# The first weight unit in token halves of 256 and 288, run between the transposes of x

**Profiler page.** One profiled execution on the slowest core, in us unless ns is written; L12 is line 12 of the kernel. 1 busy time (PEld: TensorE's weight loads), 2 busy tenths in 40 slices (PEclk: granted clock), 3 DMA queues, 4 the chain that ended last, 5 costly groups with the idle time before them and its releaser, 6 DMA issues.

```text
span 942.4 us, 17750 instructions
## 1 busy us (share of the span) xinstructions
PE 922.2 (98%) x7273; PEld 917.0 (97%) x7273; DVE 512.6 (54%) x923; ACT 259.4 (28%) x378; POOL 62.9 (7%) x64
## 2 busy tenths in 40 slices
PE   6999999999998999999999999999999999999995
PEld 6999999999998999999999999999999999999995
DVE  4567777666566333355578655555533355555452
ACT  7333332223233333222211211222212122112331
POOL 0000010000004000000024200000000000000330
PEclk8999999999999999999999999999999999999998
DMA  9221232221222222222222222222223422221312
GB/s 282 94 73 63 90 96 90 86 73 64 89 89 70 72 85 88 90 89 89 89 90 90 90 90 90 89 89 67 67 84 116 134 82 80 78 65 48 90 48 95
DMA packets 90230, 83.50 MB, mean 89 GB/s; under 512 B 1612, under 2 KB 88756, under 8 KB 90196
## 3 DMA queue, kind: packets, MB, share of 16 engines
q1 hardware_dynamic: 90196, 83.03, 28.0%
HBM read 80.65 MB, written 2.38 MB: 88 GB/s over the span
## 4 chain that ended last, share of the span: by engine, by line
PE 97%; DMA 1%; issue 0%; SPq 0%; DVE 0%; ACT 0%; ACTq 0%; DVEq 0%
PE ps_main L425 32%; PE ps_main L423 31%; PE ps_main L424 31%; DMA tok<-in_x_prompt_dram 1%; PE ps_g L544 1%; PE ps_g L455 0%; PE ps_t L455 0%; PE ps_g L545 0%; PE ps_g L464 0%; PE ps_t L529 0%; PE ps_t L448 0%; SPq L325 0%; PE ps_main L630 0%; ACT tok L808 0%; ACTq L109 0%
## 5 line engine op out<-in xcount | busy, mean ns | idle before, releaser
L423 PE MATMUL ps_main<-act_hi,w_hi 128*128 128x272 f32 x2336 | 676.5, 290 | 3.2 <-DVE sig L861 3.2
L425 PE MATMUL ps_main<-act_hi,w_lo 128*128 128x272 f32 x2336 | 677.5, 290 | 0.0
L424 PE MATMUL ps_main<-act_lo,w_hi 128*128 128x272 f32 x2336 | 672.8, 288 | 0.0
L423 PEld LDWEIGHTS ps_main<-act_hi,w_hi 128*128 128x128 f32 x2336 | 440.8, 189 | 4.3 <-DVE sig L861 3.4
L424 PEld LDWEIGHTS ps_main<-act_lo,w_hi 128*128 128x128 f32 x2336 | 441.4, 189 | 0.2 <-issue 0.2
L425 PEld LDWEIGHTS ps_main<-act_hi,w_lo 128*128 128x128 f32 x2336 | 440.1, 188 | 0.0
L645 ACT CAST w_hi<-w_raw 128x2048 fp32r<-128x2048 f32 x50 | 95.3, 1906 | 283.6 <-PE ps_main L425 283.5
L848 DVE TENSOR_TENSOR w_lo<-w_raw,w_hi 128x2048 fp32r<-128x2048 f32 x50 | 128.0, 2559 | 48.2 <-ACT w_hi L645 48.0
L650 ACT ACTIVATE w_hi<-w_raw,g_cols 128x256 fp32r<-128x256 f32 x224 | 92.5, 496 | 97.8 <-PE ps_main L425 97.4
L854 DVE SCALAR_TENSOR_TENSOR w_lo<-w_raw,g_cols,w_hi 128x256 fp32r<-128x256 f32 x224 | 91.4, 480 | 47.6 <-ACT w_hi L650 47.3
L1153 DVE TENSOR_TENSOR gate_sb<-ps_main,r_all 128x544 f32<-128x544 f32 x22 | 16.0, 725 | 73.6 <-PE ps_main L425 73.3
(11 more groups left out here) (151 smaller groups left out, 364.2 us busy)
## 6 DMA issues: line engine op xcount, KB each, us to landing
w_raw<-in_w_in_dram SPq DMA_DIRECT2D x27, 1024.0 KB, 5.1
w_raw<-in_w_gate_dram SPq DMA_DIRECT2D x11, 1024.0 KB, 5.3
w_raw<-in_w_up_dram SPq DMA_DIRECT2D x11, 1024.0 KB, 5.3
w_raw<-in_w_down_dram SPq DMA_DIRECT2D x8, 768.0 KB, 4.7
w_raw<-in_w_down_dram SPq DMA_DIRECT2D x8, 640.0 KB, 4.3
w_raw<-in_w_pa_dram SPq DMA_DIRECT2D x4, 1024.0 KB, 4.9
w_raw<-in_w_pb_dram SPq DMA_DIRECT2D x4, 1024.0 KB, 5.0
w_raw<-in_w_o_dram SPq DMA_DIRECT2D x4, 1024.0 KB, 5.0
```

The costliest lines, as they stand in the source:

```text
L423: pe.matmul(out, whi, xhi, start=(k == 0), stop=False)
L424: pe.matmul(out, whi, xlo, start=False, stop=False)
L425: last = pe.matmul(out, wlo, xhi, start=False, stop=(k == blocks - 1))
```

**Starting point.**

| | before |
|---|---|
| time, median of 3 runs | 945.96 us (945.57 to 948.23) |
| time of the profiled execution | 944.17 us |
| its span | 942.4 us |
| PE busy | 922.2 us, 98% |
| DVE busy | 512.6 us, 54% |
| ACT busy | 259.4 us, 28% |
| PE's share of the chain that ended last | 97% |
| PE idle on DMA of x (two waits) | 5.1 us |

**Task.**

```python
def trunk(x, ...):                       # D_MODEL 1024, one layer; 512 prompt + 32 sample tokens
    for l in range(DEPTH):
        xn = rmsnorm(x, norm_mix[l])     # x * rsqrt(mean(x*x) + eps) * g
        z = xn @ w_in                    # columns: u_A | v_A | B | C | h | gate_A | gate_B
        u = gelu(u_A); v = layernorm(gelu(v_A))
        a = u * spatial_gate(v, w_s, b_s)
        bconv = B * causal_depthwise_conv3(C * h)
        m = sigmoid(gate_A) * (a @ w_pa) + sigmoid(gate_B) * (bconv @ w_pb)
        x = x + m @ w_o
        x = x + swiglu(rmsnorm(x, norm_ffn[l]))
    return rmsnorm(x, norm_final), ...   # and the conv states and v rows of the sample group
```

**Patch.** The two halves of the first unit alone become 256 tokens (chunks 0 and 1) and 288 tokens. Chunk 2 of x is loaded behind the first weights. The first unit's split is signalled after each of its eight k-blocks, and both its parts are split ahead of chunk 2. TensorE does: chunks 0 and 1 turned; four k-blocks of the first tile's first half; chunk 2 turned; the other four k-blocks; chunks 3 and 4 turned; the first half of tile 1; then both second halves. The squares of chunks 1 to 4 on ScalarE stay behind the copy of chunk 4, and the spread stays in the middle of the last half tile. The PSUM of the turned chunks is laid out anew, and the reading of the first unit's tiles is done in two instructions for its unequal halves (`take_first`).

```diff
+        x_last_chunk = ps_main[:, 1, 1, 0:KD * NS].rearrange("p (m n) -> p m n", n=NS)
+        x_blocks = [ps_blocks[0], ps_blocks[1], ps_blocks[0], ps_blocks[1], x_last_chunk]
...
             load_x(0)
             load_x(1)
-            load_x(2)
             for n, done in ((0, raw_loaded[0]), (1, first_loaded)):
...
+            load_x(2)
             load_x(3)
...
-            sp.wait_ge(first_lo, 2)
+            sp.wait_ge(first_lo, KD)
...
+            def turn_x(c, taken=0):
+                pe.wait_ge(x_loaded[c], 16)
+                wait(pe, x_ready, taken)
+                turn_blocks(x_blocks[c], tok[:, c, :], ROWS[c]).then_inc(x_turned, 1)
+
+            def first_tiles(i, h, blocks, stage=None):
+                a, b = (0, FRONT) if h == 0 else (FRONT, N)
+                out = ps_main[:, i, h, 0:b - a]
+                for k in blocks:
+                    if stage is not None:
+                        pe.wait_ge(first_lo, k + 1)
...
+                    pe.matmul(out, whi, xhi, start=(k == 0), stop=False)
+                    pe.matmul(out, whi, xlo, start=False, stop=False)
+                    last = pe.matmul(out, wlo, xhi, start=False, stop=(k == KD - 1))
...
-            for c in range(CH + 1):
-                pe.wait_ge(x_loaded[c], 16)
-                if c >= 3:
-                    pe.wait_ge(x_ready, c - 2)
-                turn_blocks(x_blocks[c], tok[:, c, :], ROWS[c]).then_inc(x_turned, 1)
-            product_half(pv, 0, 0, 0, 0, KD, XN, 2 * P, first_rows)
+            turn_x(0)
+            turn_x(1)
+            pe.wait_ge(x_ready, 2)
+            first_tiles(0, 0, range(KD // 2), stage=0)
+            turn_x(2, taken=1)
+            first_tiles(0, 0, range(KD // 2, KD), stage=1)
+            turn_x(3, taken=2)
+            turn_x(4)
+            first_tiles(1, 0, range(KD))
             pe.wait_ge(x_ready, CH + 1)
-            product_half(pv, 0, 0, 0, 1, KD, XN, 2 * P)
-            product_half(pv, 0, 0, 1, 0, KD, XN, 2 * P)
+            first_tiles(0, 1, range(KD)).then_inc(tile_half, 2)
+            first_tiles(1, 1, range(KD // 2))
             spread(r_diag_x, x_diag, CH + 1, rx_spread)
-            product_half(pv, 0, 0, 1, 1, KD, XN, 2 * P)
+            first_tiles(1, 1, range(KD // 2, KD)).then_inc(tile_half, 2)
...
-                hi_times_norm(0, range(n * KD // 2, (n + 1) * KD // 2)).then_inc(first_hi, 1)
+                for k in range(n * KD // 2, (n + 1) * KD // 2):
+                    hi_times_norm(0, range(k, k + 1)).then_inc(first_hi, 1)
...
             take_x(1)
             first_unit(0, raw_loaded[0])
+            first_unit(1, first_loaded)
             take_x(2)
-            first_unit(1, first_loaded)
             take_x(3)
...
+            def take_first(i, out, r):
+                done(ph["v"], 0, 0, i)
+                dve.tensor_tensor(out[:, 0:FRONT], ps_main[:, i, 0, 0:FRONT], r[:, 0:FRONT], ALU.mult)
+                dve.tensor_tensor(out[:, FRONT:N], ps_main[:, i, 1, 0:N - FRONT], r[:, FRONT:N],
+                                  ALU.mult).then_inc(dve_out[i], 2)
...
             def first_unit(n):
-                dve.wait_ge(first_hi, n + 1)
-                lo_times_norm(0, range(n * KD // 2, (n + 1) * KD // 2)).then_inc(first_lo, 1)
+                for k in range(n * KD // 2, (n + 1) * KD // 2):
+                    dve.wait_ge(first_hi, k + 1)
+                    lo_times_norm(0, range(k, k + 1)).then_inc(first_lo, 1)
...
             first_unit(0)
+            first_unit(1)
             take_x(2)
-            first_unit(1)
             take_x(3)
```

More of the change, by code:

```diff
@@ L105, in trunk_kernel @@
     H1P = NP - HALF
+    FRONT = 2 * P
     ph = make_phases()
@@ L199, in trunk_kernel @@
         ps_blocks = [t[:].rearrange("p b (m n) -> p (b m) n", n=P) for t in ps_misc]
-        first_pair = ps_main[:, 0, :, :].rearrange("p b (m n) -> p (b m) n", n=P)
-        x_blocks = [ps_blocks[0], ps_blocks[1], first_pair, ps_blocks[0], ps_blocks[1]]
+        x_last_chunk = ps_main[:, 1, 1, 0:KD * NS].rearrange("p (m n) -> p m n", n=NS)
+        x_blocks = [ps_blocks[0], ps_blocks[1], ps_blocks[0], ps_blocks[1], x_last_chunk]
         def sem(name):
@@ L228, in trunk_kernel @@
         stats_set = sem("stats_set")
+        ones_ready = sem("ones_ready")
         consts_ready = sem("consts_ready")
@@ L465, in spread @@
                 last.then_inc(done, 1)
-            pe.wait_ge(consts_ready, 2)
+            pv = ph["v"]
+            def turn_x(c, taken=0):
[8 more added lines that the diff above has]
+                        pe.wait_ge(first_lo, k + 1)
+                    at = k * 2 * P + i * P
+                    whi, wlo = w_hi[:, 0, at:at + P], w_lo[:, 0, at:at + P]
+                    xhi, xlo = act_hi[:, XN + k, a:b], act_lo[:, XN + k, a:b]
+                    pe.matmul(out, whi, xhi, start=(k == 0), stop=False)
+                    pe.matmul(out, whi, xlo, start=False, stop=False)
+                    last = pe.matmul(out, wlo, xhi, start=False, stop=(k == KD - 1))
+                return last
@@ L469, in _ @@
+            pe.wait_ge(ones_ready, 1)
+            pe.wait_ge(consts_ready, 1)
             pe.wait_ge(g1_loaded, 16)
             pe.transpose(ps_main[:, 1, 0, 0:KD], g1_rows[:, :], ident[0:KD, 0:KD]).then_inc(g1_turned, 1)
-            for c in range(CH + 1):
-                pe.wait_ge(x_loaded[c], 16)
-                if c >= 3:
-                    pe.wait_ge(x_ready, c - 2)
-                turn_blocks(x_blocks[c], tok[:, c, :], ROWS[c]).then_inc(x_turned, 1)
-            pv = ph["v"]
-            pe.wait_ge(x_ready, 3)
@@ L481, in first_rows @@
-            def first_rows(k, h):
-                if k % (KD // 2) == 0:
-                    pe.wait_ge(first_lo, k // (KD // 2) + 1)
-            product_half(pv, 0, 0, 0, 0, KD, XN, 2 * P, first_rows)
+            turn_x(0)
[7 more added lines that the diff above has]
+            first_tiles(1, 0, range(KD))
@@ L930, in _ @@
                     dve.wait_ge(v_turned, t - 1)
-                take_times_r(p, 0, s, i, gelu_v[:, i, :], r_x)
+                if s:
+                    take_times_r(p, 0, s, i, gelu_v[:, i, :], r_x)
+                else:
+                    take_first(i, gelu_v[:, i, :], r_x)
                 if t:
@@ L1251, in _ @@
         def _(pool):
+            pool.memset(ones[:], 1.0).then_inc(ones_ready, 1)
             pool.memset(sumsq[:], 1.0).then_inc(stats_set, 1)
@@ L1256, in _ @@
             pool.memset(ident[:], 0.0).then_inc(zero_set, 1)
-            pool.memset(ones[:], 1.0).then_inc(consts_ready, 1)
             pool.wait_ge(zero_set, 1)
```

**Outcome.** The kernel now needs 0.56% more time.

The changed kernel is slower by about half a per cent: 952.04 us median (948.10 to 952.66, 12 runs) against 945.15 us (943.72 to 948.23, 12 runs) for the kernel before; the ratio is 1.0056, 95% interval 1.0041 to 1.0072. Its executions fall into two groups, eight at 951.6 to 952.7 us and four at 948.1 to 948.3 us. The ratio counts all executions and gives 5.3 us, as the means do, while the medians lie 6.9 us apart.

What follows compares the result with a forecast made beforehand. The prediction took the later of TensorE's products and the norm chain to bound the first unit, the norm chain after the change. It summed 945.96 + 3.3 (late resumption) + 1.2 (slow clock) = 950.5 us, range 947.0 to 954.0.

Steps and rivals of the forecast that it cites:

- Two paths tie before the change: First unit: TensorE's 96 products and the norm chain of ScalarE and VectorE both end near 31.5 us; the later sets the end.
- VectorE's wait for the spread: Norm chain, ahead of r_x: VectorE no longer waits 0.70 us, which offsets part of the squares' delay.
- TensorE gains an earlier start: Start of the first unit: chunk 1 split at 10.67 us, first products possible at about 11.2 us.
- The squares start 4.1 us late: ScalarE, behind the copies of chunks 3 and 4: squares start near 20.0 us, against copies done at 15.88 us before.
- The terms of that sum: Time to chunk 3 turned: 11.2 + 2.5 + 1.9 + 2 + 1.3, given as near 18.5 us.
- 0.2 us for a product at the slow clock: TensorE's first products: pace taken as 2.50 / 13, used to time the turning of chunks 2 and 3.
- TensorE is through with the unit near 30 us: End of the first unit: TensorE waits some 5 us for gelu tile 0, near 34.8 us, and resumes 3.3 us later.
- The clock's price: Behind TensorE's stand: five slow microseconds at granted clock 0.50 would cost 2.5 us; 1.2 us counted.
- the lag from the stand: TensorE's later resumption at the transposes of gelu tile 0, counted as 3.3 us.

**Why the prediction was right.**

The main cause of the measured outcome is the late norm chain (squares, root, row factors, first gelu). ScalarE's squares of x stand behind its copies of the turned chunks 3 and 4. The change makes those copies late, so the row factors, the first gelu and TensorE, which needs that gelu for its next transposes, are all late. The number that shows it: with ScalarE's squares alone moved ahead of those copies, and TensorE's program as changed, the kernel took 944.64 us, a ratio of 0.9988 (0.9978 to 0.9998) to the kernel before, where the changed kernel has 1.0056. The chain's lateness makes TensorE stand, 2.8 us of lag in the profiled execution; the other 4.9 of its 7.8 us come from slow stretches, at a granted clock of 0.50, behind that stand and behind a later one.

- Two paths tie before the change (forecast: products end as the gelu ends, near 31.5 us). Right. Delaying the squares alone by three idle ones in the kernel before made TensorE stand 2.87 us and the kernel take 949.35 us, ratio 1.0040. Of the 4.3 us by which the squares were late there, the chain took up 0.8 us, so its room was below 1 us; the prediction had counted 0.7 us for it, VectorE's wait for the spread.
- TensorE gains an earlier start (forecast: first products near 11.2 us). Right, 11.23 us in the trace against 15.50 us before, and it bought nothing: even with the squares moved early the transposes of the first gelu begin at 31.53 us, against 31.50 us before the change, after a wait of 1.36 us for the gelu.
- The squares start 4.1 us late, near 20.0 us, because chunk 3 is turned near 18.5 us. Nearly right: chunk 3 was turned at 18.27 us (17.24 + 1.03), and the squares started at 19.49 us against 15.88 us, 3.6 us late. The terms of that sum add up to 18.9 us and not to 18.5. Their 0.2 us for a product at the slow clock, 2.50 / 13, counts products that reach into the window from outside; products of 272 columns follow each other there every 0.23 us, though the 0.21 us of the changed kernel's products of 256 columns comes near it. What made up for the slip is that the pace of the first products doubled near 16 us, earlier than the sum had it.
- TensorE is through with the unit near 30 us, stands some 5 us and resumes 3.3 us late. It was through at 30.0 us and the stand was 4.31 us; it resumed 2.8 us late with the transposes and 3.5 us late with the products behind them (35.88 against 32.40 us), the rest being the slow clock.
- The clock's price, 1.2 us or about half of the full price of the one stand, was the mis-sized term. Between the first gelu's transposes and the end the lag grew by 4.9 us in the profiled execution. About half of that follows the first stand, where the granted clock was 0.50 until near 40 us (lag 2.8 to 5.3 us). The other 2.5 us follow a 3.2 us stand near 300 us that both kernels have and that the prediction left out. With throwaway products in the first stand the kernel took 947.78 us and no slow stretch followed it (1.0 us of the gain belongs to an earlier rise of the clock at the start of that execution); with both stands filled it took 946.56 us, and the lag grew by 0.07 us only.

The forecast of 950.5 us thus came out between two groups of executions, four at 948.1 to 948.3 us and eight at 951.6 to 952.7 us, and close to the mean of all twelve, 950.9 us. The mechanism was right; that the sum is so close is in part luck, since no single execution took about that time. In the profiled one, of the eight, the lag from the stand was put 0.5 us too high and the price of the clock 3.7 us too low. The other four lie 3.0 us above the median before; with the 2.8 us of the stand taken off, an estimate, the clock cost them next to nothing.

That the four and the eight differ by slow stretches is supported by the granted clock averaged over each execution: 0.991 to 0.993 in the four, 0.986 to 0.988 in the eight. Which stretch the four lack is not shown, since none of them was profiled. Nor is it shown that the change causes the slow stretch near 300 us: the profile of the kernel before lacks it, those with the squares late and with the first stand filled have it, and of 31 further executions of the kernel before the seven slowest, 946.4 to 948.1 us, have the same low mean clock of 0.986 to 0.988. So the kernel before seems to have such stretches at times as well.

**What to carry to other kernels.**

When work is started earlier on the busiest engine, look at every engine that feeds it in order: a small piece of work queued behind a copy that becomes later moves with the copy, and here 3.6 us of that cost more than the 4.3 us earlier start could give. Place such work, if its inputs are there, in the engine's idle stretch ahead of the copy. A stand of TensorE has two prices, its own length and the slow stretch that may follow; throwaway products in it show which is which.

**What the runs showed of the hardware.**

- The length of a stand alone did not decide whether the clock fell. A stand of 4.31 us was followed by a granted clock of 0.50; one of 2.87 us (the kernel before with its squares late) was not; the 3.21 us stand near 300 us was followed by it in the changed kernel (0.50 from 299 us) and not in the kernel before (1.00 from 294 to 300 us). The Trainium skill, "TensorE: Matmul & The Clock Gate", section "What's actually happening", says that the watch over TensorE's activity runs freely and does not start with the kernel. That one stand has two outcomes fits this; no run here shows where the watch was.
- At the very start the records are not the clock. In the changed kernel they say 1.00 from 11.0 to 15.5 us while products of 256 columns follow each other every 0.21 us; behind 16 us, also at 1.00, it is 0.12 us. In the kernel before, products of 272 columns follow each other every 0.23 us where 0.50 is recorded (18.0 to 20.5 us) and every 0.13 us at 1.00 (near 29 us), so the early pace is that of 1.2 GHz.
- The stand near 300 us comes from VectorE: a weight split, 2.29 us as the median of 50, took 11.04 us there, beside one GpSimd operation on SBUF data that ran for 9.56 us. TensorE waits 3.21 us for `sig`, which VectorE makes right behind this split. The kernel before:

```profile
282.88 9.56 POOL L1288 TENSOR_TENSOR resid<-act_hi,act_lo 128x4352 f32<-128x4352 f32 x1 [9.32 <-DVE act_lo L976]
```
```profile
283.54 11.04 DVE L848 TENSOR_TENSOR w_lo<-w_raw,w_hi 128x2048 fp32r<-128x2048 f32 x1 [0.75 <-ACT w_hi L645]
```

The split began 0.7 us behind the GpSimd operation and ended 2.1 us behind its end, close to its usual length. The Trainium skill, "SBUF — State Buffer", section "SBUF: two separate sides", says that the two engines share a port pair, and that of a GpSimd operation that reads SBUF and a VectorE operation with two SBUF inputs the one that starts first holds it alone for the whole instruction while the other is blocked. The times agree with it, and no run here tested it by moving the GpSimd operation.
